# A mixture-of-experts router stage rebuilt in a two-layer decoder trunk

### What is the reference?

```python
def hier_moe(x, w_coarse, b_coarse, w_fine, b_fine, w_gate, w_up, w_down):
    xt = x.reshape(n, d)                                   # n = 256, d = 1024
    coarse_p = jax.nn.softmax(xt @ w_coarse + b_coarse)    # 4 groups
    p_group, group = lax.top_k(coarse_p, 1)
    fine_logits = einsum("nd,gde->nge", xt, w_fine) + b_fine
    fine_sel = fine_logits[arange(n), group[:, 0]]         # 8 experts of that group
    p_exp, idx = lax.top_k(jax.nn.softmax(fine_sel), 2)
    gates = p_group * p_exp / sum(p_exp)
    expert = group * 8 + idx
    # for each token and each of its two experts e (hidden width 512):
    #   y[token] += gate * (silu(x @ w_gate[e]) * (x @ w_up[e])) @ w_down[e]

h = h + (mixed @ e_w_out[i])                               # layer 1: att @ o_w_out[i]
h = h + hier_moe(rms_norm(h, ln_ffn[layer]), ...)
```

### What was edited?

The last half of each output projection is computed bank by bank, and the residual adds each bank as it is done; the same holds for the last scatter, and the final store goes out in four parts. The logits are computed with tokens on the partitions in one accumulation, without the copy and the folding product. ScalarE makes one quarter of hfT and all of hf. The experts outside the chosen group are masked in a row of 32, so that one search gives the expert numbers. The slots of the first 32 tokens of an expert need only the ranks; what places overflow tokens is computed after the first gather's evictions, and the first expert products start with half of the gathered tokens. Waits and semaphores follow. The diff is cut; the lines that it takes out of the slot arithmetic, L1708 to L1745, stand in the listing above.

```diff
...
-                sp.dma_start(out.rearrange("b (t p) d -> p (b t) d", p=P)[:, t], h[:, t, :]).then_inc(S("stored"), 16)
-            sp.wait_ge(S("stored"), 16 * NT)
+                for cols in range(2):
+                    q = slice(cols * BANK, (cols + 1) * BANK)
+                    sp.wait_ge(S("moe_added"), 2 * NT + 2 * t + cols + 1)
+                    sp.dma_start(out.rearrange("b (t p) d -> p (b t) d", p=P)[:, t, q], h[:, t, q]).then_inc(
+                        S("stored"), 16)
+            sp.wait_ge(S("stored"), 16 * 2 * NT)
...
-            def project_out(src, w, first=False, last=False, part=range(KD // 2)):
+            def finish_out(src, w):
+
+                for t in range(NT):
+                    for cols in range(2):
+                        for j in range(KD // 2):
+                            i = pe.matmul(ps[:, 2 * t + cols, :], src[:, j, t * P:(t + 1) * P],
+                                          w[:, j, cols * BANK:(cols + 1) * BANK], start=False,
+                                          stop=(j == KD // 2 - 1))
...
-                for part in range(2):
-                    for kk2 in range(2):
-                        for q in range(4):
-                            i = pe.matmul(ps[32 * q:32 * q + 32, 4, part * T:(part + 1) * T],
-                                          router_w[:, l, 2 * q + kk2, GROUPS * part:GROUPS * part + 32],
-                                          hfT[:, 2 * q + kk2, :], start=(kk2 == 0), stop=(kk2 == 1),
-                                          skip_group_check=True)
+                for n, b in enumerate((0, 2, 1, 3)):
+                    if b == 1:
+                        pe.wait_ge(S("hfT_act"), l + 1)
+                    else:
+                        pe.wait_ge(S("hfT_dve"), 3 * l + (1, 0, 2, 3)[b])
+                    for k in (2 * b, 2 * b + 1):
+                        for t in range(NT):
+                            i = pe.matmul(ps[:, t, 0:GROUPS + EXPERTS], hfT[:, k, t * P:(t + 1) * P],
+                                          router_w[:, l, k, :], start=(k == 0), stop=(k == KD - 1))
                 i.then_inc(S("logits"), 1)
 
-                pe.wait_ge(S("logits_copied"), l + 1)
-                for part in range(2):
-                    for t in range(NT):
-                        i = pe.matmul(ps[:, 5, (2 * part + t) * 32:(2 * part + t + 1) * 32],
-                                      lgT[:, part, t * P:(t + 1) * P], fold[:], start=True, stop=True)
-                i.then_inc(S("logits"), 1)
-
                 pe.wait_ge(S("picked"), l + 1)
-                pe.matmul(ps[:, 5, 0:EXPERTS], upper_strict[:], both[:, 0, :], start=True, stop=True)
-                pe.matmul(ps[:, 5, EXPERTS:2 * EXPERTS], upper_strict[:], both[:, 1, :], start=True, stop=False)
-                pe.matmul(ps[:, 5, EXPERTS:2 * EXPERTS], ones[:], both[:, 0, :], start=False, stop=True)
+                pe.matmul(ps[:, 5, 0:2 * EXPERTS], upper_strict[:], both.rearrange("p t e -> p (t e)"), start=True,
+                          stop=False, skip_group_check=True)
+                pe.matmul(ps[:, 5, EXPERTS:2 * EXPERTS], ones[:], both[:, 0, :], start=False, stop=True,
+                          skip_group_check=True).then_inc(S("ranked"), 1)
                 for t in range(NT):
-                    i = pe.matmul(ps[:, 5, 2 * EXPERTS:3 * EXPERTS], ones[:], both[:, t, :], start=(t == 0),
-                                  stop=(t == 1))
+                    i = pe.matmul(ps[:, 2, 0:EXPERTS], ones[:], both[:, t, :], start=(t == 0), stop=(t == 1))
                 i.then_inc(S("ranked"), 1)
 
+                pe.wait_ge(S("hf_ready"), l + 1)
                 pe.wait_ge(S(f"sel_ready_l{l}"), 1)
...
                                           start=first, stop=last, skip_group_check=True)
-                    return i
+                            if last:
+                                i.then_inc(S("moe_summed"), 1)
...
-                    pe.wait_ge(S(f"xg_ready_l{l}"), n * 2 + 2)
+                    pe.wait_ge(S(f"xg_ready_l{l}"), n * 2 + (1 if first else 2))
...
+                            if first and kind == 0 and j == 2:
+                                pe.wait_ge(S(f"xg_ready_l{l}"), n * 2 + 2)
                             for kk2 in range(2):
...
+
+                act.wait_ge(S("hn_turned"), 4 * (2 * l + 1) + 2)
+                for k in range(2):
+                    i = act.activation(hfT[:, 2 + k, :], ps[:, 5, k * T:(k + 1) * T], ACT.Copy,
+                                       scale=gains[:, 2 * l + 1, 2 + k:3 + k])
+                i.then_inc(S("hfT_act"), 1)
+                act.wait_ge(S("rstd_ready"), l + 1)
+                for t in range(NT):
+                    i = act.activation(hf[:, t, :].rearrange("p (k f) -> p k f", k=KD),
+                                       h[:, t, :].rearrange("p (f k) -> p k f", k=KD), ACT.Copy, scale=rstd[:, t:t + 1])
+                i.then_inc(S("hf_ready"), 1)
                 preload(ACT.Exp)
...
-                dve.wait_ge(used, n)
                 for t in range(NT):
-                    tt(h[:, t, :].rearrange("p (a b) -> p a b", a=2), h[:, t, :].rearrange("p (a b) -> p a b", a=2),
-                       ps[:, 2 * t:2 * t + 2, :], ALU.add).then_inc(done, 1)
+                    for cols in range(2):
+                        q = slice(cols * BANK, (cols + 1) * BANK)
+                        dve.wait_ge(used, 4 * n + 2 * t + cols + 1)
+                        tt(h[:, t, q], h[:, t, q], ps[:, 2 * t + cols, :], ALU.add).then_inc(done, 1)
 
...
             def moe(l):
                 dve.drain()
                 dve.memset(c8, -1.0e30)
-                times_gain(2 * l + 1, hfT, 4)
-                over_rms(2 * l + 1, hf, True)
-                dve.wait_ge(S("logits"), 2 * l + 1)
-                cp(lgT.rearrange("p a b -> p (a b)"), ps[:, 4, :]).then_inc(S("logits_copied"), 1)
-                dve.wait_ge(S("logits"), 2 * l + 2)
...
-                cp(c8[:, :, 0:GROUPS], lg[:, :, 0:GROUPS])
+                n = 2 * l + 1
+                for b in (0, 2, 3):
+                    dve.wait_ge(S("hn_turned"), 4 * n + b + 1)
+                    tt(hfT[:, 2 * b:2 * b + 2, :], ps[:, 4 + b, :].rearrange("p (k t) -> p k t", t=T),
+                       bc(gains[:, n, 2 * b:2 * b + 2].unsqueeze(2), 2, T), ALU.mult).then_inc(S("hfT_dve"), 1)
+                dve.wait_ge(S("rms_ready"), n + 1)
+                dve.reciprocal(rstd[:], ss[:])
+                dve.drain().then_inc(S("rstd_ready"), 1)
+
+                dve.wait_ge(S("logits"), l + 1)
+                for t in range(NT):
+                    stt(c8[:, t, 0:GROUPS], ps[:, t, 0:GROUPS], rstd[:, t:t + 1], router_b[:, l, 0:GROUPS], ALU.mult,
+                        ALU.add)
+                for t in range(NT):
+                    stt(lg[:, t, :], ps[:, t, 0:GROUPS + EXPERTS], rstd[:, t:t + 1], router_b[:, l, :], ALU.mult,
+                        ALU.add)
                 dve.drain()
...
+                tt(fine, bc(group_of[:].unsqueeze(1), NT, EXPERTS), bc(sc[:, 2, :].unsqueeze(2), NT, EXPERTS),
+                   ALU.not_equal)
+                dve.drain()
+                stt(fine, fine, -1.0e30, lg[:, :, GROUPS:], ALU.mult, ALU.add)
+                dve.drain()
...
 
-                cp(sc[:, 4, :], idx[:, 1, :, 0])
-                cp(sc[:, 5, :], idx[:, 1, :, 1])
-                dve.drain()
-                for r in (4, 5):
-                    stt(sc[:, r, :], sc[:, 2, :], float(PER_GROUP), sc[:, r, :], ALU.mult, ALU.add)
-                dve.drain()
-                for r in range(2):
-                    for t in range(NT):
-                        tsc(pick[:, 2 * r + t, :], iota128[:, 0:EXPERTS], sc[:, 4 + r, t:t + 1], None, ALU.is_equal)
+                cp(sc[:, 4:6, :], idx[:, 1, :, 0:2].rearrange("p t r -> p r t"))
+                dve.drain()
+                expert = sc[:, 4:6, :].rearrange("p r t -> p (r t)")
+                tt(pick, bc(iota128[:, 0:EXPERTS].unsqueeze(1), 4, EXPERTS), bc(expert.unsqueeze(2), 4, EXPERTS),
+                   ALU.is_equal)
                 dve.drain()
                 tt(both, pick[:, 0:2, :], pick[:, 2:4, :], ALU.add).then_inc(S("picked"), 1)
-
...
+                tsc(slot[:, 3, :], expert, float(SLOTS), None, ALU.mult)
+
+                dve.wait_ge(S("ranked"), 2 * l + 1)
                 tt(prod.rearrange("p (r t) e -> p r t e", r=2), pick.rearrange("p (r t) e -> p r t e", r=2),
-                   bc(rank.unsqueeze(1), 2, NT, EXPERTS), ALU.mult)
-                dve.drain()
-
+                   bc(ps[:, 5, 0:2 * EXPERTS].rearrange("p (t e) -> p t e", t=NT).unsqueeze(1), 2, NT, EXPERTS),
+                   ALU.mult)
+                dve.drain()
                 dve.tensor_reduce(slot[:, 0, :], prod, AX.X, ALU.add)
...
-                dve.drain()
+                tsc(slot[:, 2, :], slot[:, 0, :], float(SLOTS), None, ALU.is_ge)
```

(95 more changed lines are left out.)

32 lines of the change are left out of this document (2 added, 30 removed).

### What does the profiler show before the change?

The page is one execution under the profiler, slowest core; times in us unless marked ns, Lnnn a source line. Parts: engine busy times, 40 slices in busy tenths (PEclk is TensorE's granted clock), DMA queues, the critical chain, the costliest instruction groups (busy, mean ns, idle before and its releaser), DMA issues.

```text
span 1625.1 us, 19969 instructions
## 1 busy us (share of the span) xinstructions
PE 1163.2 (72%) x8558; PEld 681.8 (42%) x8558; DVE 416.2 (26%) x1093; ACT 176.6 (11%) x427; POOL 33.0 (2%) x96
## 2 busy tenths in 40 slices
PE   6999996889896756655565566978556566565655
PEld 6887885778743312212221224754322122122211
DVE  1354677555333201001100101161510010011000
ACT  2223112111101000000000001141100000000000
POOL 5000000000000000000000000000000000000000
PEclk9999997787898877878877787958778778778778
DMA  6642401001038699999999998330499999999996
GB/s 144 206 148 62 127 27 53 2 2 54 9 152 358 287 429 426 426 428 426 427 427 427 427 415 310 120 144 0 165 426 428 427 426 428 428 425 427 428 426 246
DMA packets 87907, 452.77 MB, mean 279 GB/s; under 512 B 18269, under 2 KB 50183, under 8 KB 66311
## 3 DMA queue, kind: packets, MB, share of 16 engines
q1 hardware_dynamic: 87815, 451.44, 68.6%
HBM read 450.37 MB, written 1.05 MB: 278 GB/s over the span
## 4 chain that ended last, share of the span: by engine, by line
PE 44%; DMA 39%; DVE 8%; SPq 4%; DVEq 2%; issue 2%; ACT 1%; ACTq 0%
DMA arena<-in_moe_w_gate 14%; DMA arena<-in_moe_w_down 14%; DMA arena<-in_moe_w_up 11%; PE ps L996 8%; PE ps L601 6%; PE ps L751 5%; PE ps L638 5%; PE ps L1028 3%; PE ps L1005 2%; SPq L309 2%; PE ps L819 1%; PE ps L891 1%; SPq L387 1%; PE ps L824 1%; PE ps L809 1%
## 5 line engine op out<-in xcount | busy, mean ns | idle before, releaser
L996 PE MATMUL ps<-arena 128*32 128x512 f32 x1792 | 258.2, 740 | 241.1 <-DMA arena<-in_moe_w_gate 145.9
L996 PEld LDWEIGHTS ps<-arena 128*32 128x32 f32 x1792 | 70.7, 132 | 427.5 <-issue 427.5
L1028 PE MATMUL ps<-arena 128*32 128x512 f32 x896 | 129.0, 740 | 88.8 <-DMA arena<-in_moe_w_down 88.8
L1808 DVE TENSOR_TENSOR arena<-arena,ps 128x512 f32<-128x512 f32 x16 | 11.0, 688 | 521.7 <-PE ps L996 503.5
L601 PE MATMUL ps<-arena 128*128 128x256 f32 x576 | 131.8, 393 | 2.7 <-DVE arena L1341 1.6
L601 PEld LDWEIGHTS ps<-arena 128*128 128x128 f32 x576 | 113.7, 198 | 20.5 <-DVE arena L1341 2.4
L1028 PEld LDWEIGHTS ps<-arena 128*32 128x32 f32 x896 | 35.4, 133 | 173.1 <-issue 173.1
L638 PE MATMUL ps<-arena 128*128 128x256 f32 x416 | 93.0, 380 | 2.1 <-DVE arena L1398 1.4
L751 PE MATMUL ps<-arena 128*128 128x512 f32 x192 | 84.7, 601 | 0.5 <-DVE arena L1867 0.5
L638 PEld LDWEIGHTS ps<-arena 128*128 128x128 f32 x416 | 78.6, 190 | 15.0 <-issue 3.6
L922 PE MATMUL ps<-arena 128*128 128x128 f32 x512 | 65.7, 290 | 12.1 <-DVE arena L1753 12.1
(11 more groups left out here) (343 smaller groups left out, 1203.3 us busy)
## 6 DMA issues: line engine op xcount, KB each, us to landing
arena<-in_moe_w_gate SPq DMA_DIRECT2D x64, 2048.0 KB, 21.8
arena<-in_moe_w_up SPq DMA_DIRECT2D x64, 2048.0 KB, 20.4
arena<-in_moe_w_down SPq DMA_DIRECT2D x64, 2048.0 KB, 20.1
arena<-in_e_w_in SPq DMA_DIRECT2D x25, 1024.0 KB, 5.5
arena<-in_e_w_out SPq DMA_DIRECT2D x4, 2048.0 KB, 8.2
arena<-in_o_w_in SPq DMA_DIRECT2D x6, 1024.0 KB, 12.2
arena<-in_o_w_out SPq DMA_DIRECT2D x2, 2048.0 KB, 10.7
h<-in_x SPq DMA_DIRECT2D x1, 1024.0 KB, 5.2
```

What stands on the lines that cost most here:

```text
L996: strips_together(kind, block, lambda q, k, half, w, start, stop: pe.matmul(ps[32 * q:32 * q + 32, 4 + kind, :], xg[:, k, q * SLOTS:(q + 1 ...
L1028: strips_together(2, block, lambda q, k, half, w, start, stop: pe.matmul(ps[32 * q:32 * q + 32, 6 + half, :], hidT[:, k, q * SLOTS:(q + 1) ...
```

### How long did it take before?

| | |
|---|---|
| time, median of 3 runs (lowest to highest) | 1622.05 us (1621.02 to 1628.59) |
| time of the profiled execution | 1626.94 us |
| span of its profile | 1625.1 us |
| mean granted TensorE clock | 0.831 of full speed |
| busy: TensorE, VectorE, ScalarE | 1163.2, 416.2, 176.6 us |
| read from HBM | 450.37 MB |

### What was predicted before the run?

Expert weights, loaded at about 427 GB/s, bound the kernel, and the serial router stage delays their stream. 2 x 10.1 us for the router stages plus 3.3 for the residuals made 23.5, so 1622.05 becomes 1598.5 us; range 1593 to 1606.

### Faster or slower?

Change in run time: -1.6%.

| | before | after |
|---|---|---|
| median time | 1624.94 us (4 runs) | 1599.93 us (4 runs) |
| ratio, 95% interval | | 0.9842 [0.9804, 0.9879] |
| profiled execution, its span | 1626.94, 1625.1 us | 1599.27, 1597.5 us |
| first expert product, layers 0 and 1 | 537.9, 1169.0 us | 525.9, 1145.8 us |

The ratio is 25.7 us less than 1624.94, and the two profiled spans differ by 27.6. The median of after holds one execution of 1661.03 us, in which the granted clock was lower (0.748 against 0.84); the ratio leaves it out.

A forecast was written before the change was run, and what follows sets the result against it.

The forecast's parts named there:

- That it passes whole: Router stage ahead of the experts: a microsecond taken out starts the weight stream a microsecond earlier and reaches the end, twice.
- counter-case: Expert weight stream, restarted earlier, waits worse: 0.13 us more on each of 176 blocks returns all, 1622; same 0.04.
- 10.1 us less a layer: Sum of the router-stage terms, from the output projection's end to the first expert product, 30.2 us before in layer 0.
- Logits 3.2 us sooner: Behind the output projection: residual by bank and direct logits bring the logits near 6.4 us where they came at 9.6.
- The single expert choice 1.4: Router stage: one choice replaces four L1703 operations and some small ones, 1.4 us less a layer.
- The ranks after two products instead of five 1.2: Router stage: ranks wait for two products instead of five, which took 2.4 us before; 1.2 us less a layer.
- From the ranks to the gather 3.5: Between L1708 and the gather, 6.0 us: overflow arithmetic, about 3.5 of it, moves behind the gather.
- The first product not waiting for the second gathered half 0.8: Between gather and first expert product: no wait for the second gathered half, 0.8 us less a layer.
- 1.7 us less ahead of the store: Kernel's end: splitting the residual after the experts saves about 1.7 us before the store.
- The same split ahead of layer 1's norm: Between layer 0's experts and layer 1's norm: splitting the residual saves about 1.7 us.

### Why the prediction held, and what was off

**The cause.** The router stage is a serial chain in front of the stream of expert weights, and the change made it shorter. From the last product of the output projection to the first expert product it took 30.2 and 30.4 us in the two layers and takes 19.5 and 20.4: 20.7 us of the 27.6 by which the profiled spans differ (25.7 by the ratio, 0.9842 [0.9804, 0.9879]).

**That it passes whole.** The prediction said that only eight of 96 weight blocks of a layer are loaded ahead, that the transfer engines then fall idle, and that each microsecond taken out ahead of the first expert product reaches the end. The trace shows it: 0 to 5 GB/s just before the experts start and 427 GB/s behind, with expert stages of 453.5 us before and 453.7 after in layer 0. The ninth load was issued 2.0 us after the first expert product in both kernels (537.92 and 539.90 before, 525.92 and 527.91 after). With 9.6 us of idle copies put into each router stage the experts started 10.0 and 9.4 us later, and their stages stayed at 454.1 and 447.8 us. With 3.8 us of the same copies behind the gather, under the first set's products, nothing moved. The prediction's counter-case, a worse phase of the stream, with 0.13 us more on each of 176 blocks, did not come.

**The size, 23.5 us, against 25.7 measured.** The router stage was put at 10.1 us less a layer; it gave 10.7 and 10.0. That this sum came out so close is in part luck, since two of its terms missed in opposite directions, by 0.6 and 0.5 us a layer, and the interval of the ratio, 20 to 32 us, is much wider than the difference of 2. The terms, each read from the traces, with what undoing an edit alone cost where that was tried:

- Logits 3.2 us sooner: 3.8. The prediction gave one number to two edits and did not split it. Residuals put back to whole tiles cost 1.7 and 2.1 us a layer here (0.4 of the 2.1 are slower logits products), the folded logits 1.35, and making all of hfT (the transposed activations that the logits read) and hf (the rows that the gather reads) on VectorE 0.2. These add up to 3.25; the other 0.5 us was not seen in any of them alone. The direct logits are thus the smaller part, and their form gains little: 16 products with full weights take 3.76 us, 3.8 up to the first use of the logits, where strips, copy and folding took 4.1 before and 3.85 when they were put back alone. They gain by starting with the first quarter of hfT, 1.3 us sooner than with the strips put back.
- The single expert choice 1.4: 1.35. The ranks after two products instead of five 1.2: 1.3. Both are read from the two timelines and were not undone alone.
- From the ranks to the gather 3.5: 3.0. With the overflow arithmetic alone put back ahead of the selection the gather came 3.4 us later in each layer, and the ratio was 0.9879 [0.9861, 0.9897] where it is 0.9842 [0.9804, 0.9879]. It costs more there than the stretch gave back; before, it stood partly between the operations of the slots, and both together took 4.8 us (525.34 to 530.11), where the slots alone now take 1.6 (517.63 to 519.26).
- The first product not waiting for the second gathered half 0.8: from the end of the gather's 32 products to the first expert product it took 0.8 us in both layers before, while the second half was written out (531.34 + 5.79 = 537.13, then 537.92), and nothing after (520.59 + 5.40 = 525.99, then 525.92), so the term came as foreseen. The whole stretch from gather to first product fell by 1.2 us in layer 0 and 0.5 in layer 1, because the gather's products themselves took 5.8 and 6.2 us before and 5.4 and 6.6 after.

Behind the router stages the term that was mis-sized is the end: 1.7 us less ahead of the store, and 2.45 measured (from 5.64 to 3.18 us behind the last scatter product). The residual accounts for the 1.7; the other 0.8 lie behind the last addition, from whose end to the end of the span it took 3.2 us before and 2.45 after. The store by four parts is the likely reason (median landing 2.0 us for 256 KB against 2.7 for 512 KB), but it was not undone alone; with residual and store put back together the end took 5.7 us again. The same split ahead of layer 1's norm gave the 1.7 us foreseen (the norm followed the last scatter product after 2.3 us, and after 4.0 with whole tiles). The prediction's sum had 3.3 us for these two terms of about 1.7.

**What is not shown to be the change's.** 20.7, 1.7 and 2.45 make 24.9 us. The other 2.8 of the profiled difference lie elsewhere: the start up to the first projection's end was 1.3 us shorter and the last expert stage 2.1 us, while the first expert stage and layer 1's mixer behind its norm were 0.2 and 0.4 longer. In runs with the same code up to there the first projection ended between 506.0 and 510.5 us. The last expert stage took 447.8 to 448.4 us in the changed kernel and four of its variants, but 450.5 before, 450.5 with the folded logits put back and 451.0 with the residuals put back to whole tiles; whether this 2 to 3 us is chance or comes of the change is open.

The chain could be shortened further in operations rather than in arithmetic: the 16 copies of two elements each took 3.80 us, 0.24 each, and one choice of 128 elements (0.29 us) replaced four of 32 (0.92 us). The Trainium skill, page "VectorE: DVE Perf Modes", section "Rules for kernel authors", says for chained operations to minimize their count, not their semaphores; on the count the trace agrees, and no run varied the semaphores alone.

### What carries over to other kernels?

Where a stream of loads stands still until a serial stage ahead of it ends, the stage's length is the price, whatever its engines' busy share; find it by the idle transfer share in the windows just before the stream. This can hold only as long as the stream does stand still: in layer 0 of the changed kernel the blocks loaded ahead land some 4 us before the experts start, and no run made the stage shorter than that. Ask of each operation in the chain who needs its result first, and put what only the next round needs behind the first large products. When one edit changes the order and the form of an operation together, price both: of the 3.8 us by which the logits came sooner here, 3.5 came of an earlier start and 0.3 of the new form.

### What did the runs show of the hardware?

- TensorE's granted clock fell to 0.50 (1.2 of 2.4 GHz) in the router stage, where it was idle between short groups (in the kernel before 1.00 from 508 to 516 us, 0.80 from 516 to 520 with 1.1 us of products, 0.50 from 520 to 530), and stayed there into the gather. The same 32 gather products took 3.84 us at the full clock in the expert stage and between 5.27 and 6.59 us as the first gather, in layers and runs with the same gather code. In the trace of the changed kernel the clock was 0.50 from 520 to 523 us and 0.85 from 523 to 526 over layer 0's gather of 5.40 us, and 0.50 and 0.81 over layer 1's of 6.59 (1141 to 1144 and 1144 to 1147).
- ScalarE took 4.17 us for hf (two operations of 1024 elements, read with a step of eight elements), VectorE 2.20 for the same; ScalarE's squares of the same data read in order took 1.06 each, against 2.09 for each of the two operations. That is another function, so the step was not tried alone. The move to ScalarE costs nothing here, as it ends at 513.9 us, before the gather at 520.6. The Trainium skill, page "SBUF — State Buffer", section "Door 1: The DMA port swizzle", says that SBUF lines hold 16 bytes, that an access which crosses to a new line pays a penalty, and that float32 can therefore be read for free with a step of up to four elements; ScalarE's rows agree, VectorE's 1.10 us an operation do not show it.
- Up to the first projection's end, runs of the same code differed by 4.5 us (506.0 to 510.5), as much as several of the edits are worth. In the latest of them the granted clock was lower in 50 to 100 us (0.90 against 0.94) and 440 to 480 us (0.92 against 0.97) than in the trace of the changed kernel. The earliest of them had 0.91 and 0.98 there, so the first of these stretches does not explain the difference, and the cause is open.
